# A macaron layer on one core: the down projections' first group in another order with a third load buffer, row factors of the mixer norm in PSUM, and squares and saved x waited for piece by piece

### Which function is being tuned?

```python
def rmsnorm(x, w):
    xf = x.astype(jnp.float32)
    y = xf * lax.rsqrt(jnp.mean(xf * xf, axis=-1, keepdims=True) + EPS)
    return (y * w.astype(jnp.float32)).astype(x.dtype)

def swiglu(h, w_gate, w_up, w_down):
    return (jax.nn.silu(h @ w_gate) * (h @ w_up)) @ w_down

def trunk_layer(x, p, past):
    x = x + (0.5 * swiglu(rmsnorm(x, p['norm_ffn1']), p['w1_gate'], p['w1_up'], p['w1_down'])).astype(x.dtype)
    y, new_state = token_mix(rmsnorm(x, p['norm_mix']), p, past)   # u = h @ w_in, three mixers, @ w_out
    x = x + y.astype(x.dtype)
    x = x + (0.5 * swiglu(rmsnorm(x, p['norm_ffn2']), p['w2_gate'], p['w2_up'], p['w2_down'])).astype(x.dtype)
    return x, new_state
```

### Which lines change?

- First feed-forward stage: the second pair of split up blocks comes behind the first norm items instead of ahead of them (ScalarE and VectorE), the squares of the third quarter of x move from ahead of the first cast to behind the second one, and the products use the blocks in another order.
- Hand-over from up to down projections, in both feed-forward stages: the first product's chunks have three load buffers instead of two, and the first group of each product goes over the chunks in the outer loop and the column halves in the inner one.
- Norms behind the first: the last tile's squares are not added on GpSimd; TensorE adds them with a second matmul into the same bank.
- Mixer norm: the row factors stay in PSUM banks 4 to 6, every even normed tile lies in PSUM bank 7, and the odd ones have four SBUF slots. The split of the second input weight is done behind the second piece of the norm instead of behind the whole norm.
- Second feed-forward stage: VectorE waits for the last store of x after the sixth item instead of ahead of the first.

```diff
@@ -175,13 +175,16 @@
     for j, (a, b) in enumerate(PIECES):
         o = NPC * at + j
         e.wait_ge(sem, values[j])
-        wait(e, N.f.added, N.was.added + o - NPC - 1)
+        if at == KT - 1 and j == 2:
+            e.wait_ge(N.f.sum_mm, N.was.sum_mm + 1)
+        else:
+            wait(e, N.f.added, N.was.added + o - NPC - 1)
         dst = K.rms[:, a:b] if at == 0 else K.sqs[:, (o - NPC) % 2, :b - a]
         K.nc.scalar.activation(dst, K.x[:, d, a:b], ACT.Square).then_inc(N.f.sq, 1)
 
 
 def follow_pool(K, e, N):
-    for at in range(1, KT):
+    for at in range(1, KT - 1):
         for j, (a, b) in enumerate(PIECES):
             o = NPC * at + j
             e.wait_ge(N.f.sq, N.was.sq + o + 1)
@@ -191,10 +194,25 @@
 
 
 def follow_pe(K, e, N):
-    for c, (a, b) in enumerate(PIECES):
-        e.wait_ge(N.f.added, N.was.added + NPC * (KT - 2) + c + 1)
-        K.nc.tensor.matmul(K.ps[:, 4 + c, :b - a], K.ones, K.rms[:, a:b], start=True,
+
+    def before_last(c):
+        a, b = PIECES[c]
+        e.wait_ge(N.f.added, N.was.added + NPC * (KT - 3) + c + 1)
+        K.nc.tensor.matmul(K.ps[:, 4 + c, :b - a], K.ones, K.rms[:, a:b], start=True, stop=False)
+
+    def last(c):
+        a, b = PIECES[c]
+        o = NPC * (KT - 1) + c
+        e.wait_ge(N.f.sq, N.was.sq + o + 1)
+        K.nc.tensor.matmul(K.ps[:, 4 + c, :b - a], K.ones, K.sqs[:, (o - NPC) % 2, :b - a], start=False,
                            stop=True).then_inc(N.f.sum_mm, 1)
+
+    before_last(0)
+    before_last(1)
+    last(0)
+    last(1)
+    before_last(2)
+    last(2)
 
 
 def rstd_act(K, e, N, c, piece, need, bank):
@@ -243,15 +261,16 @@
     up_hi(K, e, N, 0)
     up_hi(K, e, N, 1)
     rstd_act(K, e, N, 1, QUARTERS[1], 2, 5)
-    up_hi(K, e, N, 2)
-    up_hi(K, e, N, 3)
-    squares(2)
 
     def after(i):
-        if i == 1:
-            squares(3)
-        if i in (6, 7):
-            rstd_act(K, e, N, i - 4, QUARTERS[i - 4], i - 3, i)
+        if i == 0:
+            up_hi(K, e, N, 2)
+            up_hi(K, e, N, 3)
+        if i in (1, 3):
+            squares(2 + i // 2)
+        if i == 7:
+            for c in (2, 3):
+                rstd_act(K, e, N, c, QUARTERS[c], c + 1, 4 + c)
         if i == 13:
             up_hi(K, e, N, 4)
             up_hi(K, e, N, 5)
@@ -261,21 +280,36 @@
 
 def norm_act(K, e, N):
 
-    rstd_act(K, e, N, 0, PIECES[0], 1, 4)
+    def rstd_kept(c):
+
+        r = K.ps[:, 4 + c, :PIECES[c][1] - PIECES[c][0]]
+        e.wait_ge(N.f.sum_mm, N.was.sum_mm + c + 1)
+        K.act(K.nc.scalar.activation(r, r, ACT.Ln, bias=K.eps[:, 0:1], scale=1.0 / D))
+        K.nc.scalar.activation(r, r, ACT.Exp, scale=-0.5).then_inc(N.f.rstd, 1)
+
+    rstd_kept(0)
     for c, (a, b) in enumerate(PIECES):
         for k in range(KT):
             n = KT * c + k
             e.wait_ge(N.n32, n + 1)
-            K.nc.scalar.copy(K.nh[:, k, a:b], K.nrm[:, n % 4, :b - a]).then_inc(N.hi, 1)
+            K.nc.scalar.copy(K.nh[:, k, a:b], norm_item(K, n)[:, :b - a]).then_inc(N.hi, 1)
             if c + 1 < NPC and k == 3:
-                rstd_act(K, e, N, c + 1, PIECES[c + 1], c + 2, 5 + c)
+                rstd_kept(c + 1)
+        if c == 1:
+            K.before_split_proj(e)
+            split_hi(K, e, BASE_IN + 1)
+
+
+def norm_item(K, n):
+
+    return K.nrm[:, n // 2 % 4] if n % 2 else K.ps[:, 7]
 
 
 def norm_lo(K, e, eng, N, n, done):
     c, k = divmod(n, KT)
     a, b = PIECES[c]
     e.wait_ge(N.hi, n + 1)
-    eng.tensor_tensor(K.nl[:, k, a:b], K.nrm[:, n % 4, :b - a], K.nh[:, k, a:b].bitcast(F32),
+    eng.tensor_tensor(K.nl[:, k, a:b], norm_item(K, n)[:, :b - a], K.nh[:, k, a:b].bitcast(F32),
                       ALU.subtract).then_inc(done, 1)
 
 
@@ -286,15 +320,17 @@
         for k in range(KT):
             n = KT * c + k
             if k % 2:
-                wait(e, N.lo_odd, (n - 3) // 2)
+                wait(e, N.lo_odd, n // 2 - 3)
             else:
-                wait(e, N.lo, n // 2 - 1)
-            K.nc.vector.scalar_tensor_tensor(out=K.nrm[:, n % 4, :b - a], in0=K.x[:, k, a:b],
+                wait(e, N.lo, n // 2)
+            K.nc.vector.scalar_tensor_tensor(out=norm_item(K, n)[:, :b - a], in0=K.x[:, k, a:b],
                                              scalar=K.vec[:, gain + k:gain + k + 1],
-                                             in1=K.rms[:, a:b], op0=ALU.mult,
+                                             in1=K.ps[:, 4 + c, :b - a], op0=ALU.mult,
                                              op1=ALU.mult).then_inc(N.n32, 1)
             if k % 2:
                 norm_lo(K, e, K.nc.vector, N, n - 1, N.lo)
+        if c == 1:
+            split_lo(K, e, BASE_IN + 1)
 
 
 def norm_pool(K, e, N):
@@ -317,7 +353,7 @@
 def up_weight(K, n):
 
     if n < FIRST:
-        b = n if n < BLOCKS else (0, 2, 1, 3)[n - BLOCKS]
+        b = (0, 2, 1, 3)[n % BLOCKS]
         return K.wraw[n // BLOCKS][:, b * BLK:b * BLK + BLK]
     c, q = product_at(n)
     if q in (P1, P2, P4):
@@ -464,16 +500,16 @@
             e.wait_ge(N.f.xlo, N.was.xlo + KT * tau + k + 1)
             for m in range(2):
                 if k % 4 == 0:
-                    e.wait_ge(N.f.alo, N.was.alo + 2 * m + k // 4 + 1)
+                    e.wait_ge(N.f.alo, N.was.alo + 2 * (k // 4) + m + 1)
                 for h in range(2):
                     bank = (2, 0, 4, 6)[2 * tau + m] + h
-                    q, kk, slot = ITEM_AT[2 * tau + k // 4], k % 4, 2 * m + k // 4
+                    q, kk, slot = ITEM_AT[2 * tau + k // 4], k % 4, 2 * (k // 4) + m
                     cols, w = slice(Q * h, Q * h + Q), slice(P * kk, P * kk + P)
                     mm = three(K, K.ps[:, bank, :Q], K.ahi[:, slot, w], K.alo[:, slot, w],
                                K.xh[:, q, kk, cols], K.xl[:, q, kk, cols], k == 0, k == KT - 1, loose=True)
                 if k == KT - 1:
                     mm.then_inc(N.f.prod, 1)
-            if between and tau == 0 and k == 4:
+            if between and tau == 0 and k == 6:
                 between()
 
 
@@ -823,8 +859,10 @@
             e.wait_ge(N.f.blo, N.was.blo + TERMS[m - RAWS][0] + 1)
         load(g, t, N.f.bw[m % RAWS])
         if m == 1:
-            for n in range(2, NCH - 1):
-                e.wait_ge(N.f.hclo, N.was.hclo + n - 1)
+            e.wait_ge(N.f.blo, N.was.blo + 1)
+            chunk_load(K, e, N, hs, 2)
+            for n in range(3, NCH - 1):
+                e.wait_ge(N.f.hclo, N.was.hclo + n - 2)
                 chunk_load(K, e, N, hs, n)
     for n in range(chunk, NP * NCH):
         load_chunk(n)
@@ -877,7 +915,7 @@
 
 def chunk_slot(n):
 
-    return n % 2 if n < NCH else n % STAGES
+    return n % STAGES
 
 
 def chunk_loaded(n):
@@ -890,7 +928,7 @@
     k0, k1 = CHUNKS[n % NCH]
     if n == NCH - 1:
         return h_block(K, KF - 1, 0, 0)
-    buf = K.est[n % 2] if n < NCH else K.stg[n % STAGES]
+    buf = (K.est if n < NCH else K.stg)[n % STAGES]
     return buf[:, :(k1 - k0) * HALF]
 
 
@@ -944,13 +982,16 @@
             e.wait_ge(N.f.summed, N.was.summed + 3 * (FT - PLAIN))
         else:
             e.wait_ge(N.f.x_upd, N.was.x_upd + UPDATES[g - 3])
-        for h in range(2):
-            for k in range(KF):
-                if d == 0 and h == 0 and k % 2 == 0:
-                    e.wait_ge(N.f.hclo, N.was.hclo + NCH * p + k // 2 + 1)
-                cols, w = slice(HALF * k + Q * h, HALF * k + Q * h + Q), slice(P * k, P * k + P)
-                mm = three(K, K.ps[:, bank + h, :Q], hi[:, w], lo[:, w], K.hbh[p % 2][:, cols],
-                           K.hbl[p % 2][:, cols], k == 0, k == KF - 1)
+        if d == 0:
+            order = [(h, k) for k in range(KF) for h in range(2)]
+        else:
+            order = [(h, k) for h in range(2) for k in range(KF)]
+        for h, k in order:
+            if d == 0 and h == 0 and k % 2 == 0:
+                e.wait_ge(N.f.hclo, N.was.hclo + NCH * p + k // 2 + 1)
+            cols, w = slice(HALF * k + Q * h, HALF * k + Q * h + Q), slice(P * k, P * k + P)
+            mm = three(K, K.ps[:, bank + h, :Q], hi[:, w], lo[:, w], K.hbh[p % 2][:, cols],
+                       K.hbl[p % 2][:, cols], k == 0, k == KF - 1)
         mm.then_inc(N.f.grp, 1)
 
 
@@ -1059,11 +1100,9 @@
 def proj_act(K, e, M, t, parts):
 
     nc = K.nc
-    if t == 0:
-        K.before_split_proj(e, M)
-    else:
+    if t:
         e.wait_ge(M.proj_mm, IN_START[t])
-    split_hi(K, e, BASE_IN + t + 1)
+        split_hi(K, e, BASE_IN + t + 1)
     plan = IN_PLAN[t]
     if -1 in parts:
         parts[-1]()
@@ -2155,7 +2194,7 @@
 
     def __init__(self, norms, done):
         self.sq = (0, 2 * 4, 2 * 4 + NPC * KT)[norms]
-        self.added = (0, 4, 4 + NPC * (KT - 1))[norms]
+        self.added = (0, 4, 4 + NPC * (KT - 2))[norms]
         self.sum_mm = (0, 4, 4 + NPC)[norms]
         self.rstd = (0, 4, 4 + NPC)[norms]
         self.nrm = done * (2 * KT)
@@ -2363,7 +2402,7 @@
         K.hbuf = at("hbuf", X0 + 5 * T, [2, T])
```

(32 more changed lines are left out.)

### What does the profiler show before the change?

One profiled execution on the slowest core, in us unless ns is written; L12 is line 12 of the kernel. 1 busy time (PEld: TensorE's weight loads), 2 busy tenths in 40 slices (PEclk: granted clock), 3 DMA queues, 4 the chain that ended last, 5 costly groups with the idle time before them and its releaser, 6 DMA issues.

```text
span 2105.1 us, 35907 instructions
## 1 busy us (share of the span) xinstructions
PE 2016.4 (96%) x15187; PEld 1949.1 (93%) x15187; DVE 1237.5 (59%) x1775; ACT 756.3 (36%) x1171; POOL 244.1 (12%) x288
## 2 busy tenths in 40 slices
PE   6999999999999989789999999989999999999999
PEld 5999999999999979559699978989999999989999
DVE  6856555656666554465445295257555555566664
ACT  5433333334333343553232244234333333343331
POOL 0000000000000430230211063200000000000000
PEclk9999999999999999999999999999999999999999
DMA  4222222236865341211011102312232223378664
GB/s 152 78 98 100 108 83 98 100 133 253 346 239 204 119 164 48 95 32 42 22 41 42 45 1 116 124 47 84 92 116 97 85 92 116 126 287 321 232 222 156
DMA packets 56993, 260.92 MB, mean 124 GB/s; under 512 B 6373, under 2 KB 10837, under 8 KB 47361
## 3 DMA queue, kind: packets, MB, share of 16 engines
q1 hardware_dynamic: 41888, 194.44, 25.3%
q0 software_dynamic: 14944, 64.19, 7.8%
HBM read 199.45 MB, written 59.15 MB: 123 GB/s over the span
## 4 chain that ended last, share of the span: by engine, by line
PE 75%; issue 12%; DVE 7%; DMA 2%; ACT 2%; POOL 1%; SPq 0%; DVEq 0%; ACTq 0%; POOLq 0%
PE ps L169 71%; PE ps L1248 1%; DVE sb_nrm L292 1%; POOL sb_rms L189 1%; DVE sb_seg L1943 1%; DMA sb_down_raw<-wb 1%; DVE sb_h_lo L927 1%; DMA sb_h_first_raw<-h_kept 1%; DMA sb_h_raw<-h_kept 0%; PE ps L1558 0%; PE ps L1759 0%; PE ps L1536 0%; DMA sb_x<-x 0%; DVE sb_down_lo L872 0%; DVE ps L1433 0%
## 5 line engine op out<-in xcount | busy, mean ns | idle before, releaser
L169 PE MATMUL ps<-sb_xh,sb_up_hi 128*128 128x272 f32 x2432 | 702.7, 289 | 10.9 <-DVE sb_xl L399 10.9
L169 PE MATMUL ps<-sb_xl,sb_up_hi 128*128 128x272 f32 x2432 | 702.9, 289 | 0.0
L169 PE MATMUL ps<-sb_xh,sb_up_lo 128*128 128x272 f32 x2432 | 700.9, 288 | 0.0
L169 PEld LDWEIGHTS ps<-sb_xh,sb_up_hi 128*128 128x128 f32 x2432 | 460.6, 189 | 12.7 <-DVE sb_xl L399 12.6
L169 PEld LDWEIGHTS ps<-sb_xh,sb_up_lo 128*128 128x128 f32 x2432 | 460.1, 189 | 0.0
L169 PEld LDWEIGHTS ps<-sb_xl,sb_up_hi 128*128 128x128 f32 x2432 | 459.9, 189 | 0.0
L169 PE MATMUL ps<-sb_h_hi,sb_down_hi 128*128 128x272 f32 x1188 | 342.3, 288 | 2.0 <-DVE sb_down_lo L872 2.0
L169 PE MATMUL ps<-sb_h_hi,sb_down_lo 128*128 128x272 f32 x1188 | 343.6, 289 | 0.0
L169 PE MATMUL ps<-sb_h_lo,sb_down_hi 128*128 128x272 f32 x1188 | 341.3, 287 | 0.0
L169 PE MATMUL ps<-sb_nh,sb_whi 128*128 128x362 f32 (+1 forms) x696 | 231.9, 333 | 7.3 <-ACT sb_fq L1109 4.4
L169 PE MATMUL ps<-sb_nl,sb_whi 128*128 128x362 f32 (+1 forms) x696 | 230.0, 330 | 0.0
(11 more groups left out here) (309 smaller groups left out, 2723.5 us busy)
## 6 DMA issues: line engine op xcount, KB each, us to landing
sb_down_raw<-wb SPq DMA_DIRECT2D x92, 704.0 KB, 5.4
sb_up_raw<-wa SPq DMA_DIRECT2D x44, 1024.0 KB, 4.8
sb_h_raw<-h_kept SPq DMA_DIRECT2D x60, 544.0 KB, 6.1
sb_wraw<-wm SPq DMA_DIRECT2D x17, 1024.0 KB, 4.8
h_kept<-sb_hs_b POOLq DMA_DIRECT2D x20, 816.0 KB, 4.7
h_kept<-sb_hbuf POOLq DMA_DIRECT2D x42, 272.0 KB, 2.3
h_kept<-sb_hs_a POOLq DMA_DIRECT2D x20, 544.0 KB, 3.2
sb_h_first_raw<-h_kept SPq DMA_DIRECT2D x10, 544.0 KB, 4.7
```

Source lines behind the costliest of these rows:

```text
L169: mm = K.nc.tensor.matmul(out, a, b, start=first and n == 0, stop=last and n == 2, skip_group_check=loose)
```

### How fast was the old version?

| what | value |
|---|---|
| median of three runs | 2109.59 us |
| the profiled execution | 2106.9 us, span 2105.1 us, mean granted clock 0.987 |
| TensorE matmul busy | 2016.4 us (96%), 15187 matmuls |
| VectorE, ScalarE, GpSimd busy | 1237.5, 756.3, 244.1 us |
| matmuls of the second down stage, from 1912 to 2100 us | 1499 in 188.00 us |
| VectorE update of x from PSUM, 544 columns (line 976) | 720 ns each |

### What did the forecast say?

TensorE, 96% busy, was taken to bound the kernel, leaving only gaps and half-clock stretches to win: 5 + 3.5 + 4 + 1.3 + 3 + 3.5 = 20.3 us, giving 2089.3 us, 8 times in 10 between 2083.5 and 2098.0.

### Faster or slower?

About level: a run takes 0.38% less time than it did.

The changed kernel takes 2101.74 us (median of seven runs, 2100.08 to 2103.18), the kernel before beside it 2109.33 us (seven runs, 2108.5 to 2110.62). The ratio is 0.9962, with a 95% interval of 0.9952 to 0.9971: faster by 7.6 us, where 20 us were forecast, and outside the forecast range of 2083.5 to 2098.0 us. The profiled execution of the changed kernel has a span of 2100.0 us, 5.1 us less than the one before. That is less than the 7.6 us of the medians, since the profiled execution of before was itself a short one (2106.9 us).

What follows compares the result with a forecast made beforehand.

Steps and rivals of the forecast that it cites:

- two casts and 2.01 us of squares leave the path, 3 us won: Kernel start: squares of 2.01 us and two casts leave the path to the first product, about 3 us won.
- the third buffer takes a load of 3.69 us out of the chain, and the new order doubles the work from each chunk: Up-to-down hand-overs: a third load buffer and a new first-group order win 5 us in the first, 3.5 us in the second.
- Twice the work from each chunk: Up-to-down hand-overs: the first group gets twice the work from each chunk; part of the 5 and 3.5 us counted.
- TensorE's lost time of 6.8 and 7.8 us: Two hand-overs: TensorE loses 6.8 of 40 us and 7.8 of 42 us against the undisturbed down stage's matmul pace.
- the weight load of 12.11 us: Second hand-over: this load already lies on the chain, an earlier start meets it sooner, so only 3.5 us counted.
- 600 ns forecast: Mixer norm: VectorE's multiply falls from 913 ns to about 600 ns with factors in PSUM.
- 7 us less VectorE work in 24 tiles: Mixer norm: faster multiplies save VectorE 7 us; about 4 us won at TensorE's wait for ScalarE's first copy.
- The forecast charged 3 us for it: Mixer norm: the moved weight split puts about 3 us of VectorE work back ahead of the norm's end.
- The end of the squares without GpSimd: Start of the mixer norm: the last squares skip GpSimd, 1.3 us won.
- 5.3 us were forecast: Mixer norm: about 4 us at the wait for the first copy and 1.3 us at the norm's start.
- 3.5 us forecast: Second norm: the store of 4.93 us no longer holds the first item, row factors follow close behind, about 3.5 us won.

### Why was the prediction wrong?

The direction was right; the sum was not. It added up 20.3 us of gain and gave 2089.3 us, and 2101.74 us were measured, against 2109.33 us for the kernel before.

**Main cause of the measured gain.** Two parts of the change carry it, each shown by undoing it alone: with two load buffers instead of three for the first product's chunks the kernel took 2108.43 us, and with the mixer norm's row factors back in SBUF 2109.24 us. Either is within 0.1% of the kernel before. The two costs, 6.7 and 7.5 us, sum to more than the net gain of 7.6 us, because other parts of the change lose time: the traces show a loss at the start, and one in the mixer norm. There the new layout with its moved weight split and the factors in SBUF reached the first copy out of PSUM 4.0 us later than the kernel before (35.32 against 31.34 us behind the last update of x), and the factors in PSUM won 7.0 us from that point, which leaves 3.0 us net.

**The start: the step "two casts and 2.01 us of squares leave the path, 3 us won" failed in the traces.** It looked at the path to the first product alone, and there it held in part (21.62 to 19.70 us, 1.9 us). The squares left that path, but stand on the chain of waits again at 20.48 us, ahead of the second half of the product. The step left out the path to that second half, which needs the row factors of the third and fourth quarter of x. The change makes their sums wait behind tile 6 instead of tile 4: the last square sums were ready at 31.3 us and summed over partitions at 37.2 us, VectorE idled 5.06 us, and TensorE waited 2.23 us at 39.94 us. By the first down operand the changed kernel was 2.93 us behind, not 3 us ahead. With the sums behind tile 4 again VectorE idled 0.97 us and that operand's cast came at 486.95 instead of 491.03 us; with the whole old first stage it came at 487.81 us. The timed medians of these two kernels were only 1.8 and 1.0 us below that of the changed one, inside the intervals; how much of the loss at the start reaches the end in a typical execution stays open.

**The two hand-overs: the step "the third buffer takes a load of 3.69 us out of the chain, and the new order doubles the work from each chunk" was half right, and its term, 8.5 us, too large.** The load did not leave the chain whole: two chunk loads stood on it in the first hand-over before, 3.69 and 2.22 us, and one of 4.70 us stands on it in the changed kernel, 1.2 us less. From the cast of the first down operand to the remainder of the second group's weight the traces give 2.67 and 2.41 us, 5.1 us in all. The load buffer won them: with two buffers again the same stretches took 22.12 and 21.79 us, against 19.26 and 19.51 us in the changed kernel and 21.93 and 21.92 us before. The order won nothing: with the order of the first group alone undone, the time stayed at 2102.64 us and the second group started at 512.05 instead of 511.97 us. "Twice the work from each chunk" removes TensorE's waits inside the group, but behind it stands the second group's weight, whose remainder VectorE makes only after all chunk remainders, a sum of weights and five sums of hidden tiles. So the waits for chunks inside the two first groups, 8.7 us in all, became one wait behind each of them, 4.15 and 4.35 us. The forecast priced TensorE's lost time of 6.8 and 7.8 us as if the chunks were the last thing it waited for. The second hand-over was also expected to give some back to the weight load of 12.11 us; the load stayed on the chain with 12.08 us, and 0.9 us were lost between the second group's weight and the end.

**The mixer norm: the multiply was priced rightly (600 ns forecast, 599 and 586 ns measured), the step "7 us less VectorE work in 24 tiles" was not.** With the split back behind the norm VectorE's pass from its first multiply to the last pair of tiles took 19.11 us, against 23.04 us in the kernel before: 3.9 us less. The forecast took 24 times the difference of the means. But VectorE's records overlap where a multiply waits: the two multiplies of the pair at 745.42 us in the kernel before have records of 0.59 and 1.29 us and last 1.80 us together, and a pair of tiles there took 2.18 us and later in the norm 2.03 us, against 1.70 to 1.83 us in the changed kernel.

The moved split then took this away again. In the changed kernel VectorE's multiplies stopped from about 754.8 to 759.4 us, 4.6 us, because VectorE waits for ScalarE's 1.90 us cast before it can make the remainders; this put 4.0 us into its pass (19.11 to 23.07 us). The forecast charged 3 us for it. Since the cast of 1.9 us no longer stands behind the norm, the net loss is smaller: with the split back behind the norm the first copy came 26.18 instead of 28.35 us after the last update of x, TensorE's wait for it fell from 4.4 to 2.2 us, and the gate's cumulative sum came 2.8 us sooner. That kernel took 2098.84 us, 2.9 us less than the changed one, though the intervals of the two overlap. The end of the squares without GpSimd, put at 1.3 us, gave 0.65 us (4.40 to 3.75 us from the last update of x to the first multiply). In all the norm gave 3.0 us up to the first copy and 3.4 us up to the gate's cumulative sum, where 5.3 us were forecast.

What made the multiply slow is settled. With the factors in SBUF, a multiply that starts beside a GpSimd subtraction took 1.36 us and one that runs alone 0.58 us, with the same inputs in SBUF. The Trainium skill, page "SBUF — State Buffer", section "SBUF: two separate sides", says that a VectorE instruction with two SBUF inputs and a GpSimd one that reads SBUF exclude each other for a whole instruction. By that rule the multiply would wait out GpSimd's 0.96 us; the trace agrees roughly, with 0.78 us more than the 0.58 us when GpSimd is idle.

**The second norm: 3.5 us forecast, 1.04 us measured.** Ahead of the first multiply VectorE waited 4.99 us for the store of x before, and 3.94 us for the row factors in the changed kernel. So once the store is out of the way the row factors bound it, and the norm gave 1.04 us up to the first product. Another 1.51 us came in the up projections behind it: the windows from 1383 to 1400 us have a granted clock of 0.80 before (part of it at 1.2 GHz) and 1.00 in the changed kernel (2.4 GHz throughout). From the first product to the first down operand passed 462.46 us before and 460.95 us in the changed kernel. But with only the order of the first down group undone, which changes nothing there, it was 462.46 us again, at a clock of 0.90 in that window. Of the seven kernels with the changed norm in front of this stage four took 460.95 to 460.97 us and three 462.46 or 462.47 us. So these 1.51 us follow TensorE's clock and can't be credited to the change; whether its shorter idle time ahead of the stage (3.13 instead of 4.89 us) makes the fast start more likely, no run tests. The Trainium skill, page "TensorE: Matmul & The Clock Gate", section "What's actually happening", calls the length of the slow stretch behind a start variable from run to run; these traces agree, with 460.95 and 462.46 us for the same instructions.

**What the forecast didn't have.** From the gate's cumulative sum to the first product of the second feed-forward, a stage that no part of the change touches apart from the last norm, passed 558.29 us before and 559.13 us in the changed kernel, and 557.13 to 560.28 us in six kernels that differ elsewhere. Without the norm's 1.04 us the changed kernel lost 1.88 us here. About 1.5 us of it come where the output projection starts: TensorE had waited 3.94 us there, against 2.35 us before, and a stretch of 6 us behind the wait had a granted clock of 0.50 (1.2 GHz throughout), against 0.72. Why it waited longer stays open. An early gain can so shrink or grow by some 1.5 us, which bounds how exactly single traces can be added up.

### What carries over to other kernels?

When operations are moved ahead of a product, price every consumer behind them, the second half too: an order that starts TensorE 1.9 us earlier lost 4.85 us by the next stage in the trace, 4.1 us of it because the sums behind it were moved later as well. When a wait is removed, look at what the next group waits for; waits of 4.15 and 4.35 us stood right behind those taken away. And when VectorE and GpSimd work side by side, keep one of a two-input operation's operands in PSUM: here it brought the multiply from a mean of 913 ns down to about 590 ns and was worth 7.5 us against the same kernel with the factors in SBUF (about 3 us net against the kernel before), while the place of the output gave nothing. Price such a saving by the spacing of the operations in the timeline and not by the sum of their records: 7 us of records were 3.9 us of time. When a cast and its remainder are moved into the middle of a chain, count the stop of the engine that waits for the cast, 4.6 us here for a cast of 1.90 us.

### What did the runs show of the hardware?

- The place of one input decides over a collision: the multiply into PSUM took 599 ns with the factor in PSUM and 1211 ns with it in SBUF, beside GpSimd; with GpSimd idle and both inputs in SBUF it took 610 ns into PSUM, and 584 ns into SBUF.
- GpSimd's subtraction of 362 columns took 1075 ns in the kernel before and 900 ns in the changed kernel, but also 898 ns with the factors back in SBUF. There the two start together and the multiply does the waiting (1.36 us instead of 0.58 us), so VectorE alone pays. In the kernel before GpSimd started 0.24 us behind a multiply, at 745.66 us, while that multiply was still running, and both were longer than alone: the subtraction 1.17 us, against 0.83 us for the last one of the norm, with VectorE idle, and VectorE's next multiply 1.29 us.
- Identical stretches differ by 1.5 us with TensorE's clock: 462.46 or 460.95 us for the second up stage, depending on whether the window behind its start was granted 0.80 to 0.90 or 1.00 of full speed; four of the eight kernels measured show each.
